# Two-layer hybrid decoder step: orders at seven places, and the HGRN levels 5 and 6 moved behind the third gate unit

### Which function is being tuned?

```python
def swiglu(h, w_gu, w_down):
    gate, up = jnp.split(h @ w_gu, 2, axis=-1)          # D_FF = 2816
    return (jax.nn.silu(gate) * up) @ w_down

def chunked_gated_linear_recurrence(q, k, v, g, s0, scale):
    # S_t = diag(exp(g_t)) S_{t-1} + k_t^T v_t ; o_t = scale * q_t S_t
    ...
    def step(S, inp):
        qc, kc, vc, gc = inp
        b = jnp.cumsum(gc, axis=1)
        rel = b[:, :, None] - b[:, None, :]
        decay = jnp.exp(jnp.where(mask, rel, -jnp.inf))
        attn = jnp.einsum('bthk,bshk,btshk->bhts', qc, kc, decay) * scale
        o_intra = jnp.einsum('bhts,bshv->bthv', attn, vc)
        o_inter = jnp.einsum('bthk,bhkv->bthv', qc * jnp.exp(b), S) * scale
        b_last = b[:, -1]
        k_dec = kc * jnp.exp(b_last[:, None] - b)
        S_new = S * jnp.exp(b_last)[..., None] + jnp.einsum('bshk,bshv->bhkv', k_dec, vc)
        return S_new, o_intra + o_inter
    ...

def hgrn2_mixer(u, w_in, gn, w_out, lb, s0):
    z = u @ w_in
    q, f, i, g = jnp.split(z, cuts, axis=-1)
    q = jax.nn.silu(q)
    log_f = jnp.logaddexp(jnp.log(lb), jnp.log1p(-lb) + jax.nn.log_sigmoid(f))
    k = (1.0 - lb) * jax.nn.sigmoid(-f)
    o, s = chunked_gated_linear_recurrence(heads(q), heads(k), heads(i), heads(log_f), s0, 1.0)
    o = rms_norm(o, gn) * jax.nn.silu(heads(g))
    return o.reshape(B, T, HGRN_I_DIM) @ w_out, s

def trunk(...):
    for li in range(DEPTH):
        h = h + 0.5 * swiglu(rms_norm(h, ffn1_norm[li]), ffn1_w_gu[li], ffn1_w_down[li])
        m, s = mixer(rms_norm(h, mix_norm[li]), ...)     # gla_mixer or hgrn2_mixer
        h = h + m
        h = h + 0.5 * swiglu(rms_norm(h, ffn2_norm[li]), ffn2_w_gu[li], ffn2_w_down[li])
        gate = jax.nn.sigmoid(rms_norm(h, ple_norm[li]) @ ple_w_gate[li])
        h = h + gate * (p[li] @ ple_w_proj[li])
    return rms_norm(h, final_norm), new_gla, new_hgrn
```

### Which lines change?

1. HGRN: level 4 alone follows the second gate unit, levels 5 and 6 both follow the third.
2. HGRN: VectorE evicts the third gate unit right behind the gates of level 6; the weight splits that stood ahead of it go behind the suffix sums in `mix`.
3. HGRN: `gate_end` on VectorE stands before the weight split of its step.
4. The eviction of the diagonal stands before the differences of level 1; in the first group the diagonal's products no longer wait for the fourth gate tile (`x_out`), and the values do.
5. HGRN `mix`: the second half of the keys is turned between the second and the third output tile.
6. FFN: the product for the last hidden tile is made by VectorE, no longer by GpSimd.
7. The end of layer 0: the last ple gate product counts off the tiles of u that it has read (`u_free`), and ScalarE and VectorE write the next FFN's u tile by tile behind it; its split of a weight unit comes last.

```diff
--- before.py
+++ after.py
@@ -107,7 +107,7 @@
 
 
         self.steps = [("g", 0, ("diag",)), ("v", 0, (0,)), ("v", 1, (1,)), ("v", 2, (2,)),
-                      ("v", 3, (3, 4) if self.gla else (3,)), ("g", 1, (5,) if self.gla else (4, 5)), ("g", 2, (6,))]
+                      ("v", 3, (3, 4) if self.gla else (3,)), ("g", 1, (5,) if self.gla else (4,)), ("g", 2, (6,) if self.gla else (5, 6))]
         self.g3_unit = self.start + self.nfeat + 7
         self.norm = 1 if self.gla else 5
 
@@ -262,7 +262,7 @@
         "diag_mm diag_out sdiag_out slvl_out chunk_exp qin_made ksuf_made ksuf_exp kdec_made dec_made "
         "kd_turned kds_turned vec_turned vec_made kd_out u_mm s_made kmask_made us_mm snew_made o_mm os_mm "
         "sq_mm sq_out ks_made seqmask_made os_out o_out osq_made var_mm var_ln ors_made og_pre og_silu og_made og_made_p out_hi out_lo ple_t ple_sig "
-        "p_turned p_feat p_hi p_lo p_out ple_mm ple_x y_even y_made y_turned ssq_turned y_out_a y_out_v"
+        "p_turned p_feat p_hi p_lo p_out ple_mm ple_x u_free y_even y_made y_turned ssq_turned y_out_a y_out_v"
     ).split()
     s = {n: ctx.enter_context(nc.semaphore(n)) for n in names}
     raw_sem = [s["raw0"], s["raw1"], s["raw2"], s["raw3"]]
@@ -534,7 +534,7 @@
         def unit_ready(n):
             pe.wait_ge(s["lo_made"], n + 1)
 
-        def products(slot, nk, k0, kt_total, bank, xh, xl, m0=0, kw=P, before=None, w0=0, cut=HALF):
+        def products(slot, nk, k0, kt_total, bank, xh, xl, m0=0, kw=P, before=None, w0=0, cut=HALF, read=None):
 
             for k in range(nk):
                 kk = k0 + k
@@ -545,6 +545,8 @@
                         mm = pe.matmul(ps[:, bank + hf, 0:t1 - t0], weights(slot, w0 + k, wk, m0, P, kw),
                                        x[:, kk - w0, t0:t1],
                                        start=(kk == 0 and part == 0), stop=(kk == kt_total - 1 and part == 2))
+                if read is not None and k < nk - 1:
+                    mm.then_inc(read, 1)
             return mm
 
         def wait_u(e):
@@ -724,6 +726,8 @@
                     pe.wait_ge(s["x_out"], 2)
                 if u == 0 and c == 4:
                     pe.wait_ge(s["diag_out"], gr.gi + 1)
+                    if gr.has_r:
+                        pe.wait_ge(s["x_out"], 4)
                 for k in range(2):
                     kk = 2 * u + k
                     for part, (x, w) in enumerate(((UH, WH), (UL, WH), (UH, WL))):
@@ -736,7 +740,7 @@
             gi = gr.gi
             pe.wait_ge(s["feat_out"], gr.feat0 + gr.nfeat)
             if gr.has_r:
-                pe.wait_ge(s["x_out"], 4)
+                pe.wait_ge(s["x_out"], 3)
             if not gr.gla:
                 pe.wait_ge(s["q_made"], 2 * (gi - 1))
                 pe.wait_ge(s["k_made"], gi - 1)
@@ -819,13 +823,13 @@
             pe.wait_ge(s["lvl_out"], LEVELS * (gi + 1))
             pe.wait_ge(s["feat_out"], gr.feat0 + gr.nfeat + 2)
             for j in range(4):
+                if NH == 4 and j == 2:
+                    pe.wait_ge(s["kd_out"], N_KD[gi] + 1)
+                    keys(1)
                 h = j // gr.vt_per_head
                 for c in range(NCH):
                     pe.matmul(ps[:, 4 + j, c * P:(c + 1) * P], V[:, c, j * P:(j + 1) * P], AT[:, h * NCH + c, :],
                               start=(c == 0), stop=False, skip_group_check=True)
-            if NH == 4:
-                pe.wait_ge(s["kd_out"], N_KD[gi] + 1)
-                keys(1)
 
             pe.wait_ge(s["kd_out"], N_KD[gi + 1])
             update(0)
@@ -962,8 +966,8 @@
                         pe.wait_ge(s["p_out"], 8 * l + m + 3)
                     elif m >= 6:
                         pe.wait_ge(s["ple_t"], 8 * l + m - 3)
-                    products((n + i) % RING, KT_D, 0, KT_D, 2 * (m % 4), UH, UL, before=wait_u(e) if m == 0 else None)\
-                        .then_inc(s["mm_units"], 1)
+                    products((n + i) % RING, KT_D, 0, KT_D, 2 * (m % 4), UH, UL, before=wait_u(e) if m == 0 else None,
+                             read=s["u_free"] if l == 0 and m == KT_D - 1 else None).then_inc(s["mm_units"], 1)
                 if m == 0:
                     norm(e)
 
@@ -1460,8 +1464,17 @@
 
         def ple(l):
             e, n = 4 * l + 3, START["ple", l]
+
+            def next_high(tiles):
+
+                for k in tiles:
+                    act.wait_ge(s["u_free"], k + 1)
+                    high_out(e + 1, k)
+
             for i, m in enumerate(PLE_ORDER):
-                ahead(n + i)
+                last = l == 0 and m == KT_D - 1
+                if not last:
+                    ahead(n + i)
                 if m == 0:
                     norm(e)
                     for kt in range(2):
@@ -1473,24 +1486,25 @@
                     square_out(e + 1, 0)
                     if l == 1:
                         scaled_out(0)
+                if last:
+                    next_high(range(4))
                 if m >= 2:
                     square_out(e + 1, m - 1)
                     if l == 1:
                         scaled_out(m - 1)
-                if m == KT_D - 1 and l == 0:
-
-                    act.wait_ge(s["mm_units"], n + len(PLE_ORDER))
-                    high_out(e + 1, 0)
+                if last:
+                    next_high((4, 5))
                 act.wait_ge(s["ple_t"], 8 * l + m + 1)
                 act.activation(GT[:, m, :], GT[:, m, :], ACT.Sigmoid).then_inc(s["ple_sig"], 1)
             if l == 0:
-                for m in range(1, 4):
-                    high_out(e + 1, m)
+                next_high((KT_D - 2,))
+                act.wait_ge(s["mm_units"], n + len(PLE_ORDER))
+                act.wait_ge(s["h_done"], 8 * (e + 1) + KT_D)
+                high_out(e + 1, KT_D - 1)
             square_out(e + 1, KT_D - 1)
             if l == 0:
-                for m in range(4, KT_D):
-                    high_out(e + 1, m)
-            else:
+                ahead(n + len(PLE_ORDER) - 1)
+            if l == 1:
                 scaled_out(KT_D - 1)
 
 
@@ -1665,6 +1679,13 @@
 
                 dve.wait_ge(s["prod_mm"], prod_no(F, k, "P3"))
                 dve.tensor_tensor(tG[:, t2], ps[:, 4 * (k % 2) + 1, 0:HALF], rstd[:, t2], ALU.mult).then_inc(s["prod_out"], 1)
+
+            def last_hidden():
+
+                dve.wait_ge(s["prod_out"], nth(F, 4, NK - 1, 4))
+                dve.wait_ge(s["silu_done"], NF * (F + 1))
+                dve.wait_ge(s["hid_mul"], NF * (F + 1) - 1)
+                dve.tensor_tensor(HID[:, NF - 1, :], tG[:, :], tU[:, :], ALU.mult).then_inc(s["hid_mul"], 1)
 
             def hid_low(f):
 
@@ -1712,6 +1733,8 @@
             out12(NK - 1)
             for f in range(10, NF):
                 hid_low(f)
+                if f == 11:
+                    last_hidden()
                 if f == 16:
                     low(base + UP_UNITS + 2)
             for m in range(KT_D):
@@ -1779,11 +1802,11 @@
                     gate_key(gr)
                     n += 1
                     continue
+                if not gr.gla and j == 7:
+                    gate_end(gr)
                 ahead(n)
                 if gr.gi == 1 and j == 1:
                     log_sigmoid(gr)
-                if not gr.gla and j == 7:
-                    gate_end(gr)
                 if gr.g == 1 and j == 0:
                     dve.wait_ge(s["og_made"], 2 * gr.gi)
                     dve.wait_ge(s["og_made_p"], 2 * gr.gi)
@@ -1808,10 +1831,10 @@
                         feature_out(gr, gr.nfeat, n - 1, OG[:, 4 * gr.g, :])
                         if not gr.gla:
                             level_gates(gr, 0)
-                        level_diffs(gr, 1)
                         if gr.has_r:
                             gates_out(gr, (3,))
                         diagonal(gr)
+                        level_diffs(gr, 1)
                     elif lv and lv < 4:
                         level(gr, lv)
                         level_out(gr, lv - 1)
@@ -1823,7 +1846,10 @@
             level_out(gr, 4)
             level_keys(gr, 6)
             level_gates(gr, 6)
-            ahead(n + 1)
+            if gr.gla:
+                ahead(n + 1)
+            else:
+                feature_out(gr, gr.nfeat + 2, gr.g3_unit - 1, OG[:, 4 * gr.g + 2, :])
 
         def diagonal(gr):
 
@@ -1951,6 +1977,7 @@
 
         def gate_end(gr):
             k = gr.gi - 1
+            dve.wait_ge(s["kx_made"], k)
             dve.wait_ge(s["gd_ln"], k)
             for h in range(4):
                 for g, x in zip(head_parts(G, gr, h), head_parts(GX, gr, h)):
@@ -1961,7 +1988,8 @@
         def mix(gr):
             gi, NH = gr.gi, gr.NH
 
-            ahead(gr.g3_unit)
+            if gr.gla:
+                ahead(gr.g3_unit)
             dve.wait_ge(s["qt_made"], LEVELS * (gi + 1))
             dve.wait_ge(s["gate_made"], (LEVELS + 1) * (gi + 1))
```

(21 more changed lines are left out.)

### What does the profiler show before the change?

One profiled execution on the slowest core, in us unless ns is written; L12 is line 12 of the kernel. 1 busy time (PEld: TensorE's weight loads), 2 busy tenths in 40 slices (PEclk: granted clock), 3 DMA queues, 4 the chain that ended last, 5 costly groups with the idle time before them and its releaser, 6 DMA issues. The chain is left out here.

```text
span 2299.8 us, 41766 instructions
## 1 busy us (share of the span) xinstructions
PE 2245.3 (98%) x17519; PEld 2190.4 (95%) x17519; DVE 1585.8 (69%) x2132; ACT 1086.9 (47%) x1567; POOL 441.0 (19%) x283
## 2 busy tenths in 40 slices
PE   7999999999999999999999999998998999999998
PEld 6999999989899999999999999997988899999998
DVE  7888833557568888535788883459578678886344
ACT  5555622343545555323555562264365455555234
POOL 5222201112021221201122220104022112222001
PEclk9999999999999999999999999999999999999999
DMA  3434332224242333333233333322232323333331
GB/s 114 111 93 110 95 101 81 84 74 121 68 126 82 96 107 99 97 90 93 63 104 105 98 97 99 82 82 65 81 104 78 91 80 99 103 95 99 102 93 49
DMA packets 385752, 213.33 MB, mean 93 GB/s; under 512 B 6959, under 2 KB 379342, under 8 KB 385566
## 3 DMA queue, kind: packets, MB, share of 16 engines
q1 hardware_dynamic: 385344, 210.59, 32.3%
q0 software_dynamic: 32, 0.03, 0.0%
q10 hardware_dynamic: 190, 0.05, 0.0%
HBM read 198.98 MB, written 11.67 MB: 92 GB/s over the span
## 5 line engine op out<-in xcount | busy, mean ns | idle before, releaser
L598 PE MATMUL ps<-u_diffs,w_high 128*128 128x272 f32 x2560 | 487.4, 288 | 2.7 <-ACT ps L1161 2.7
L598 PEld LDWEIGHTS ps<-u_diffs,w_high 128*128 128x128 f32 x2560 | 401.5, 188 | 3.5 <-issue 3.5
L2176 POOL TENSOR_TENSOR hidden<-t_gate,t_up 128x544 f32<-128x544 f32 x88 | 228.7, 2599 | 764.2 <-ACT t_gate L1184 764.2
L598 PE MATMUL ps<-u_diffs,w_low 128*128 128x272 f32 x1280 | 368.9, 288 | 0.0
L1546 DVE TENSOR_TENSOR w_low<-w_raw,w_high 128x1024 fp32r<-128x1024 f32 x205 | 263.8, 1304 | 97.0 <-ACT w_high L1062 96.8
L545 PE MATMUL ps<-hid_high,w_high 128*128 128x272 f32 x1408 | 291.2, 288 | 3.8 <-DVE w_low L1546 2.1
L545 PE MATMUL ps<-hid_high,w_low 128*128 128x272 f32 x1408 | 289.5, 288 | 0.0
L545 PE MATMUL ps<-hid_low,w_high 128*128 128x272 f32 x1408 | 289.2, 287 | 0.0
L598 PE MATMUL ps<-u_high,w_low 128*128 128x272 f32 x960 | 278.2, 290 | 0.0
L598 PE MATMUL ps<-u_low,w_high 128*128 128x272 f32 x960 | 276.0, 287 | 0.0
L598 PE MATMUL ps<-u_high,w_high 128*128 128x272 f32 x960 | 274.9, 286 | 0.7 <-DVE w_low L1642 0.7
(11 more groups left out here) (262 smaller groups left out, 4218.0 us busy)
## 6 DMA issues: line engine op xcount, KB each, us to landing
w_raw<-in_ffn_w_gu_dram SPq DMA_DIRECT2D x176, 512.0 KB, 5.1
w_raw<-in_ffn_w_down_dram SPq DMA_DIRECT2D x64, 512.0 KB, 4.6
w_raw<-in_hgrn_w_in_dram SPq DMA_DIRECT2D x32, 512.0 KB, 4.2
w_raw<-in_gla_w_in_dram SPq DMA_DIRECT2D x25, 512.0 KB, 4.2
w_raw<-in_ffn_w_down_dram SPq DMA_DIRECT2D x32, 384.0 KB, 4.2
w_raw<-in_ple_w_gate_dram SPq DMA_DIRECT2D x16, 512.0 KB, 4.6
states_s<-in_state_gla_dram SPq DMA_DIRECT2D x8, 512.0 KB, 5.6
out_gla_s_dram<-states_s SPq DMA_DIRECT2D x8, 512.0 KB, 3.5
```

Of the source, the lines that this page charges most:

```text
L598: mm = pe.matmul(ps[:, bank, 0:HALF], half_slot(w, base, h)[:, k * P:(k + 1) * P], x(k), start=start and k == 0 and part == 0, stop=k == K ...
L2176: pool.tensor_tensor(HID[:, f, :], tG[:, :], tU[:, :], ALU.mult).then_inc(s["hid_mul"], 1)
```

### How long did it take before?

| | before |
|---|---|
| time, median of 3 runs | 2303.7 us (2302.86 to 2304.66) |
| profiled execution, its own time | 2301.7 us |
| span in the profile | 2299.8 us |
| mean granted clock of TensorE | 0.994 |
| PE busy (TensorE matmul) | 2245.3 us, 98% |
| DVE busy (VectorE) | 1585.8 us, 69% |
| ACT busy (ScalarE) | 1086.9 us, 47% |
| POOL busy (GpSimd) | 441.0 us, 19% |

### What was predicted before the run?

TensorE was taken as the bound, busy 2245.3 of 2299.8 us; savings of 12.6 + 2.2 + 1.6 + 1.3 + 2.9 + 1.5 = 22.1 us, less 6 coming back, left 16: 2287.5 us, range 2282.5 to 2294.

### Did it help?

The kernel now needs 1.3% less time.

The changed kernel takes 2273.12 us (2272.97 to 2273.34) against 2303.28 us (2300.11 to 2304.66): 30.2 us less, ratio 0.9869, 95% interval 0.9857 to 0.9881. The profiled execution has a span of 2271.5 us, 28.3 us less than before. The same 17519 matmuls keep TensorE busy for 2235.0 us (2245.3 before), so its idle time fell from 54.5 to 36.5 us and its busy time by 10.3 us.

The account below looks back on a forecast made before the run.

Parts of the forecast that it names:

- The main cause: Both HGRN groups' fourth gate units: early eviction removes a 4.3 us wait and 2.0 us of half clock each, 12.6 us.
- the last hidden tile: FFN: making its product on VectorE was put at 1.5 us together with the diagonal's eviction ahead of the differences.
- the diagonal's eviction: HGRN: moving it ahead of the differences was put at 1.5 us together with the last hidden tile on VectorE.
- Half of 2.6: HGRN: the earlier end of the gate saves perhaps half of 2.6 us of wait, entered as 1.3 us.
- Too much was taken off: 6 us deducted from the 22.1 us sum for new key waits, the states' load, later evictions and renamed waits.
- The decayed keys: Behind the fourth gate unit in each HGRN group: they come at about 1766, some 1 us of new wait each.
- The states' load: HGRN: the states' second load, released by the decayed keys' product, costs as much as their wait, some 1 us a group.
- late evictions and renamed waits: Evictions done later, and waits that merely change name, may take 2 us more back.
- the end of layer 0: Reading ahead at the end of layer 0 saves up to 2.9 us.

### Why was the prediction too small?

The change was forecast to save 16 us, to 2287.5 us with 2282.5 to 2294 as the range; it saved 30.2, to 2273.1 us. The largest part of that is one order on VectorE, the early eviction of the third gate unit (12.6 us); the largest part of what the forecast lacked is GpSimd's last hidden product, made by VectorE (5.9 us).

**The main cause was right in kind, and its size came out right by luck.** The change lets VectorE evict the third HGRN gate unit ahead of two weight splits and the suffix sums. Before, TensorE stood still for 4.26 us in each of two groups and then ran the start of the fourth gate unit at a granted clock of 0.50, which is 1.2 GHz. The prediction had 12.6 us for both together, and matched matmuls in the two traces give 12.6. But it took the last group's stretch of 5.1 us for both groups, at 2.0 us each: the first group had only 3.0 us of it, worth 1.3, and the last group's was worth 2.3 (22 matmuls at their usual 0.125 us take 2.75 us). The waits themselves were worth 9.1 us instead of 8.5, which made it up. With that eviction alone put back late the kernel took 2287.9 us, 14.7 us more: waits of 5.2 us twice, and 21 matmuls in 4.9 us at 0.50 behind them, where the changed kernel runs 43 in 5.1 us at 1.00. The Trainium skill, "TensorE: Matmul & The Clock Gate", "What's actually happening", says that the array is throttled by default and that activity releases it; by that rule, the trace agrees: the half clock comes behind the pause and ends while the unit runs without a gap.

**The step that failed first: the last hidden tile was sized by the waits of the rows.** The last hidden product's move from GpSimd to VectorE was put, with the diagonal's eviction, at 1.5 us in all. The two gave 5.9 + 2.9 = 8.8 us, over half of what the forecast lacks; with 8.8 in place of 1.5 it would have been 2280.2 us. With the product alone back on GpSimd the kernel took 2280.8 us, 7.7 us more. The sizing looked at VectorE's and TensorE's rows and not at GpSimd's. These are TensorE's rows for the two places in the kernel before (us in total, times, longest us), and GpSimd's for the last of the four products:

```profile
PE ps L545 <- DVE w_low L1546: 2.1, 4, 0.5
PE ps L545 <- DVE hid_low L1672: 1.7, 4, 0.4
...
PE ps L730 <- DVE attn L1832: 1.3, 2, 0.6
```

```profile
2093.73 8.52 POOL L2176 TENSOR_TENSOR hidden<-t_gate,t_up 128x544 f32<-128x544 f32 x1 [12.42 <-ACT t_gate L1184]
```

This one product lasted 8.5 us in each of the four FFNs, where the 88 products of this kind had a median of 2.4. VectorE was splitting all the while, and each split reads two SBUF operands. With VectorE standing still for it the product took 1.68 us (2277.3 us for the kernel), so the cause is the two engines together, not the product. The Trainium skill, "SBUF — State Buffer", "SBUF: two separate sides", says that a GpSimd operation and a VectorE operation with two SBUF inputs lock each other out of a shared port pair. The trace agrees and shows more: GpSimd's product ended only 1.2 us behind the last of twelve VectorE operations (eleven splits of hidden tiles and one of a weight unit) that followed each other.

**The small waits were worth more than their rows.** A wait of 1.31 us for the query tile gave 1.5 us, one of 0.63 us for the diagonal's eviction 0.9, and 0.95 us in two waits for the last hidden tile 1.5. The idle time is counted from the modelled end of a matmul, which overlaps the next one. The diagonal's eviction gave 2.9 us, with the 0.3 us waits behind it, and was part of the 1.5.

**"Half of 2.6" for the gate end was wrong.** Both whole waits went, 3.0 us. With this order alone undone they came back, with 1.3 us each, and the kernel took 2277.6 us, 4.5 us more. The split ahead of the gate end stood still for 3.85 us, waiting for ScalarE; the forecast took the move as a swap of two pieces of work, where one of them was a pause that the other (3.4 us) fills.

**Too much was taken off.** 6 us were to come back. The decayed keys gave 2.8 us, 2 x 1.2 us by their rows, for the 2 us forecast. The states' load, put at 2 us, stopped nothing, and late evictions and renamed waits gave 0.5 us in place of 2. At the end of layer 0, 4.7 us were gained and 2.4 given back: 2.3 net for 2.9 forecast.

**What no step had: clock that falls behind small waits.** Of the 28.3 us of span, 10.3 are busy time of the same 17519 matmuls. By matched starts, half clock accounts for about 6.5 of them: 3.5 in the fourth gate units (4.0 forecast), 1.4 at the end of layer 0 and 1.6 in the last out projection, both behind waits of 0.4 to 1.9 us, which the forecast left out. Most of the other 4 is no clock but the matmuls ahead of the waits that went, whose modelled tails the next ones now overlap: at the two waits of the last FFN the same 15 matmuls were busy for 2.55 us before and 2.03 us after, at a granted clock of 1.00 both times, and the four FFNs make 2.1 of the 4. The half-clock stretches come and go, but at places that recur: that in the last out projection stands in the kernel before and in four of the six kernels tried, not in the changed one.

**The level move brings no time.** In the kernel before TensorE waited 0.6 us in each group for GpSimd's query product. With the levels put back where they were and everything else as in the change, that wait stayed away, so the other orders had ended it already. The move costs a wait of 0.9 us for the values and a longer one for the keys, 1.2 us against 0.6. For the keys, ScalarE's eviction of level 5 now waits for TensorE and holds up the two exponentials behind it: that for the decayed keys starts at 1743.05 us in the last group, against 1740.41 with the levels as they were. So with the old levels TensorE waited for 5.1 us less. But it was busy for 5.0 us more, most of it three stretches at half clock, and the kernel took 2273.7 us, no different from the change. The gain is in the orders: a kernel with the eviction, the last hidden product and the level move alone took 2288.9 us. Of the other 15.8 us the small orders made 12.4 by matched starts; the rest was a longer wait for the values (1.2 us) and half clock that came and went with them.

**Open.** Whether the half clock in the kernel with the old levels is chance or comes from its order was not tried; if it is chance, the old levels are the better ones. Its four executions lay between 2272.9 and 2275.6 us at granted clocks of 0.992 to 0.995, those of the change between 2273.0 and 2273.3 at 0.995 to 0.996. The diagonal's two orders, the turned keys and the end of layer 0 were not undone alone, but together with the gate end; the figure of each is from matched starts.

### What carries over to other kernels?

Where TensorE is 98% busy, list every wait of it with the order of work on the engine that ends it, and look there for a pause that other work could fill: two orders on VectorE were worth 12.6 and 3.0 us here. Take a wait at more than its row says, by 0.2 to 0.3 us for matmuls this short, and add the half clock that follows a longer one. On the path to a wait, look for one instruction that lasts far longer than its like (8.5 us against a median of 2.4): it is held up, and another engine may do the work in 0.7 us.

### What did the runs show of the hardware?

- GpSimd's 128x544 product lasted 8.5 us beside an unbroken stream of VectorE's SBUF splits and 1.68 us with VectorE standing still.
- VectorE made the same product in 0.72 us (the changed kernel's `hidden<-t_gate,t_up`):

```profile
2066.88 0.72 DVE L1688 TENSOR_TENSOR hidden<-t_gate,t_up 128x544 f32<-128x544 f32 x1
```

- TensorE's clock also falls to 0.50 where it is hardly idle, behind waits of about a microsecond or less: 18 matmuls in 3.4 us against 35 in the same out projection at full clock. In the kernel with the old levels TensorE was even busy for all of the 3.4 us ahead of such a stretch, with 0.3 us as the longest wait near it (us, busy of PE, PEld, DVE, ACT, POOL, then PEclk, DMA, GB/s):

```profile
1758.90:1762.30 3.40, 3.40 (x31) 3.36 (x31) 0.35 (x1) 0.81 (x3) 0.00 (x0) 0.99 0.00 0
1762.10:1765.50 3.40, 3.40 (x12) 2.17 (x11) 2.87 (x5) 3.28 (x7) 0.00 (x0) 0.52 0.00 0
```

- The executions of the kernel before lay 6.1 us apart (2299.35 to 2305.49), those of the change 0.4 us. The granted clock goes with the time: 0.996 and 0.994 in the two below 2301 us, 0.991 to 0.992 in the five above 2304. That the changing stretches make the spread is likely, but no trace of the longer ones was taken.
